# First MLP matmuls of two token groups placed between the groups of the memory attention's output projection

### What does this kernel compute?

```python
mix = ...                                            # token mixer, (2048, 1024)
xa = memory_cross_attention(...)                     # (2048, 512)
x = x + jnp.concatenate([mix, xa], axis=-1) @ w_out  # (1536, 1024)
h2 = rms_norm(x, norm_mlp_g[layer])
x = x + squared_relu_mlp(h2, mlp_w_up[layer], mlp_w_down[layer])   # 1024 -> 4096 -> 1024

def rms_norm(x, g):
    xf = x.astype(jnp.float32)
    y = xf * lax.rsqrt(jnp.mean(xf * xf, axis=-1, keepdims=True) + RMS_EPS)
    return (y * g.astype(jnp.float32)).astype(x.dtype)

def squared_relu_mlp(h, w_up, w_down):
    return jnp.square(jax.nn.relu(h @ w_up)) @ w_down
```

### Which lines change?

On TensorE, after `opx` of group 2 come the first four up blocks (j = 0 to 3) of group 0, and after `opx` of group 3 the first four of group 1; then `nm_pe` of group 3, and the rest of the first pass. The first pass goes through four blocks for all token groups and then the other four, where it went through all eight blocks of one group after the other. ScalarE's list follows, and its reciprocal root of a group now stands right behind that group's squares, where it stood behind the squares of the next group. VectorE's and GpSimd's lists are the same; no operation is added or left out.

```diff
     def up_order(hp):
         if hp == 0:
-            return [(j, g) for g in range(4) for j in range(8)]
+            return [(4 * i + j, g) for i in range(2) for g in range(4) for j in range(4)]
         return [(2 * i + jj, g) for i in range(4) for g in range(4) for jj in range(2)]
...
                 if g > 0 and o == 4:
                     nm_pe(pe, l, 1, g - 1, next_bank())
                 opx_pe(pe, l, g, o)
+            if g >= 2:
+                for j in range(4):
+                    up_pe(pe, l, 0, j, g - 2)
+        nm_pe(pe, l, 1, 3, next_bank())
         for hp in range(4):
             for n, (j, g) in enumerate(up_order(hp)):
-                if hp == 0 and n == 2:
-                    nm_pe(pe, l, 1, 3, next_bank())
+                if hp == 0 and n < 8:
+                    continue
                 up_pe(pe, l, hp, j, g)
...
         for g in range(NG):
             nm_sq_act(act, l, 1, g)
-            if g > 0:
-                nm_rs_act(act, l, 1, g - 1)
+            if g >= 2:
+                for j in range(4):
+                    up_act(act, l, 0, j, g - 2)
+            nm_rs_act(act, l, 1, g)
         for hp in range(4):
             for n, (j, g) in enumerate(up_order(hp)):
-                if hp == 0 and n == 1:
-                    nm_rs_act(act, l, 1, 3)
+                if hp == 0 and n < 8:
+                    continue
                 up_act(act, l, hp, j, g)
```

### What does the profiler show before the change?

How to read it: one execution, slowest core, us unless ns; L and a number is a source line. 1 busy time by engine, 2 the same in 40 slices (tenths; PEclk the granted TensorE clock), 3 DMA queues, 4 the chain that set the end, 5 groups by cost and what they waited for, 6 DMA issues and landing times.

```text
span 3716.2 us, 54406 instructions; the slowest of 8 cores (3700.2 to 3716.2 us)
## 1 busy us (share of the span) xinstructions
PE 3362.5 (90%) x18587; PEld 1639.8 (44%) x18920; DVE 1521.4 (41%) x2411; ACT 1822.1 (49%) x2912; POOL 663.1 (18%) x883
## 2 busy tenths in 40 slices
PE   3789889999989889999999769999997778899999
PEld 1456534444444434444445324444444444344444
DVE  3656634222466534221155476221165664431222
ACT  3667556223547565224447644234447665554222
POOL 2445401000022101000010031000024442010000
PEclk8888999999999999999999979999999999999999
DMA  6131222433220021443234403342311122132333
GB/s 136 18 46 24 30 35 35 56 47 40 41 29 13 13 26 32 57 54 38 35 69 117 90 1 46 48 61 35 40 23 24 24 27 32 23 40 35 40 40 102
DMA packets 259882, 160.05 MB, mean 43 GB/s; under 512 B 4768, under 2 KB 248736, under 8 KB 259616
## 3 DMA queue, kind: packets, MB, share of 16 engines
q0 software_dynamic: 225888, 116.24, 25.2%
q1 hardware_dynamic: 33728, 40.31, 3.5%
HBM read 255.98 MB, written 16.78 MB: 73 GB/s over the span
## 4 chain that ended last, share of the span: by engine, by line
PE 74%; ACT 9%; DVE 8%; issue 5%; POOL 2%; DMA 1%; ACTq 0%; DVEq 0%; another core or an unknown queue 0%; SPq 0%; POOLq 0%
PE ps L429 72%; DVE hT L496 2%; POOL mixT L1285 1%; DVE scr L1256 1%; ACT mixT L1144 1%; DVE mixT L1251 1%; ACT mixT L1142 1%; ACT mixT L1151 1%; DVE xT L760 1%; PE ps L1414 1%; ACT mixT L1160 1%; DVE mixT L692 1%; ACT scr L670 1%; ACT scr L673 1%; ACT mixT L1127 1%
## 5 line engine op out<-in xcount | busy, mean ns | idle before, releaser
L429 PE MATMUL ps<-hT,wslot 128*128 128x512 bf16 x6762 | 1561.4, 385 | 97.9 <-DVE mixT L692 36.9
L429 PE MATMUL ps<-mixT,wslot 128*128 128x512 bf16 (+1 forms) x4544 | 1063.0, 381 | 38.2 <-DVE xT L760 11.5
L429 PEld LDWEIGHTS ps<-hT,wslot 128*128 128x128 bf16 x6944 | 678.6, 99 | 900.4 <-issue 178.0
L820 DVE TENSOR_TENSOR xT<-ps,xT 128x512 f32<-128x512 f32 x512 | 351.9, 691 | 1189.9 <-PE ps L429 1189.9
L801 ACT ACTIVATE scr<-ps 128x512 f32<-128x512 f32 x512 | 304.9, 595 | 865.0 <-PE ps L429 862.8
L429 PEld LDWEIGHTS ps<-mixT,wslot 128*128 128x128 bf16 x4640 | 455.1, 98 | 586.1 <-issue 53.6
L429 PE MATMUL ps<-scr,wslot 128*128 128x512 bf16 (+1 forms) x1099 | 271.2, 370 | 1.2
L803 ACT ACTIVATE mixT<-scr 128x512 bf16<-128x512 f32 x384 | 242.1, 630 | 36.2 <-ACT scr L801 1.1
L416 POOL DMA_DIRECT2D wslot<-wdn x64 | 56.2, 878 | 733.6 <-PE ps L429 733.6
L416 POOL DMA_DIRECT2D wslot<-wup x64 | 56.4, 881 | 622.1 <-PE ps L429 604.7
L429 PE MATMUL ps<-scr,cstb 128*128 128x512 bf16 x443 | 139.6, 386 | 27.1 <-ACT scr L1514 8.5
(11 more groups left out here) (162 smaller groups left out, 3353.0 us busy)
## 6 DMA issues: line engine op xcount, KB each, us to landing
wslot<-wup POOLq DMA_DIRECT2D x64, 512.0 KB, 6.1
wslot<-wdn POOLq DMA_DIRECT2D x64, 512.0 KB, 5.7
wslot<-win POOLq DMA_DIRECT2D x53, 512.0 KB, 5.9
wslot<-wout POOLq DMA_DIRECT2D x24, 512.0 KB, 5.6
xT<-x SPq DMA_DIRECT2D x8, 1024.0 KB, 24.7
wslot<-wkv POOLq DMA_DIRECT2D x16, 512.0 KB, 6.2
y<-xT SPq DMA_DIRECT2D x6, 1024.0 KB, 4.2
ud<-scr SPq DMA_DIRECT2D x8, 512.0 KB, 6.4
```

Of the source, the lines that this page charges most:

```text
L429: ins = pe.e.matmul(out, a, b, start=i == 0, stop=i == len(pairs) - 1)
L820: dve.e.tensor_tensor(xT[:, o, gs(g)], ps[:, mlp_bank["dn", l, hp, o, g], :], xT[:, o, gs(g)], ALU.add).then_inc(*up("dnadd", (l, hp, o, g)))
```

### How fast was the old version?

| | |
|---|---|
| time, median of 3 (lowest to highest) | 3715.47 us (3712.14 to 3718.13) |
| the profiled execution's own time | 3717.82 us |
| its span on the slowest core (core 4) | 3716.2 us |
| spans of the other cores | 3700.2 to 3711.0 us |
| TensorE matmul busy | 3362.5 us, 90% |
| VectorE busy | 1521.4 us, 41% |
| ScalarE busy | 1822.1 us, 49% |
| GpSimd busy | 663.1 us, 18% |
| mean granted TensorE clock, core 4 | 0.971 of full speed |
| share of TensorE in the chain that ended last | 74% |

### What was predicted before the run?

VectorE was taken to set the pace in the projection, with TensorE stopping on full banks and the rest of the MLP bound by TensorE. 3715.5 - 20.7 of waits + 1.2 of new ones = 3696 us, 8 in 10 between 3689 and 3706.

### Faster or slower?

Faster: a run takes 0.56% less time than it did.

The changed kernel took 3696.27 and 3695.24 us, and its ratio to the kernel before is 0.9944 (95% interval 0.992 to 0.9968), so 20.8 us of some 3716 are saved (12 to 30 us). The profiled execution took 3696.27 us, with 3694.6 us of span on core 4.

What follows compares the result with a forecast made beforehand.

Steps and rivals of the forecast that it cites:

- full banks stopped TensorE: Output projection: VectorE needs 12.4 us a group against TensorE's 8.8, so the eight banks fill; waits of 20.7 us go.
- the weaker half: Projection's last two groups: 32 up matmuls, 7.0 us, behind each give TensorE 15.8 us against at most 12.4 on VectorE.
- The sum of the waits: Projection, four layers: 11.5 us for additions, 7.5 for the root's bank and 1.7 more, 20.7 us saved.
- the five waits on the root: TensorE's waits for the root's bank, 9.0 us listed; only four at 1.87 us, 7.5 us, were counted.
- The new wait: Before group 3 in the up pass: 7.0 us of blocks leave TensorE waiting some 0.3 us a layer, 1.2 in all.
- The way to the other side: Each layer, relu and square delay last two groups' hT some 2 us each, weights 4 us late: 3728 us; slower 0.04.

### Why was the prediction right, and where it was not?

**The main cause.** The kernel became 20.8 us faster (ratio 0.9944, interval 0.992 to 0.9968) because TensorE hardly stops any more while the memory attention's output projection runs. Over the four layers the stretch from the first sum of squares to the first down matmul fell from 342.2 to 319.5 us, by 22.7 us, with no change in the work. Most of it comes from one line on ScalarE: with the reciprocal root put right behind the squares of its own group, and nothing else changed, the kernel took 3696.48 us against 3715.76 us and the stretch lost 19.4 us.

**That full banks stopped TensorE, and that the gain is their sum: right.** The prediction was 3696 us, 3689 to 3706; measured were 3695.24 and 3696.27 us. Before, a group cost VectorE about 12.4 us (4.87 of additions, 5.39 of `hT`, 2.12 of idling for the root) while TensorE had 8.6 us of matmuls for it (8.64 us from one sum of squares to the next where no wait stands between). The prediction had 8.8 us, from 0.219 us for a matmul; matmuls of a run begin 0.216 us apart, and the 0.219 came from dividing a stretch that holds the longer record of its last matmul. Nothing hangs on that. After the change the waits for the projection's additions, the root's bank and the squares are gone from the list. That the kernel's time came out within 1 us is in part luck: in the stretch the sum was 3.2 us too small (19.5 against 22.7 us), and executions of the kernel before lie between 3712 and 3721 us.

The Trainium skill, page "Perfetto Trace Analysis", section Optimization Strategy, says that the same gap repeating on the engine that should be saturated can mean that there is no room in SBUF or PSUM for the next tile. The trace agrees: in the kernel before, the first and the last layer show the same waits for the readers of PSUM banks, 1.29, 1.87 and 1.48 us.

**What frees the banks: right that both halves do, but the weaker half stood first.** The prediction put the 32 up matmuls behind each of the last two groups first (15.8 us of TensorE work against 12.4 us on VectorE) and the removed 2.12 us of idling second, and gave neither a price of its own. Tried apart, the second is the larger. The up blocks with the root left late gave 15.5 us in the stretch (3700.4 us for the kernel, ratio 0.9957, interval 0.9938 to 0.9977); the root alone gave 19.4 us. The intervals of the two ratios overlap, but the stretch differs in each of the four layers, and the mean span of the eight cores tells the two apart: 3692.8 us with the up blocks (five executions, 3691.6 to 3693.8) and 3688.1 us with the root alone (four, 3687.1 to 3689.1), beside 3709.1 us for the kernel before. The halves overlap: 15.5 + 19.4 is 34.9, and together they bring 22.7.

The root was late because ScalarE's list had the next group's squares before it: the sum of squares was ready, and the root began 4.88 us later, after squares that themselves waited for VectorE's additions. Hence VectorE finished the additions and then stood for 2.12 us, and the root's own bank stayed taken for those 4.88 us. Which of the two filled the banks more was not tried; moving the root ends both. With the root early VectorE's group still takes 10.08 us, more than TensorE's, but eight banks bridge that for so short a stage: one wait of 0.52 us for an addition is left and one of 0.43 us for the squares. The up blocks remove these two and bring one of 0.29 us, which is their own share beside the early root: 322.8 - 319.5 = 3.3 us over four layers. In the time of the whole kernel that share is not clear of the spread: the mean span of the cores is 3687.1 us with both (two executions) and 3688.1 us with the root alone.

The same section of the Trainium skill's "Perfetto Trace Analysis" proposes to interleave stages that are limited by different engines. Here that does work, 15.5 us in the stretch, but the order of ScalarE's list gave more without it, 19.4 us.

**The sum of the waits: two terms were mis-sized.** The prediction counted 20.7 us of waits and 1.2 us of new ones, 19.5 us net; the stretch lost 22.7.

- One of the five waits on the root was left out as one too many for four layers. It does belong: it stands in the third layer's projection and measures 1.08 us, as the line below shows, in the kernel that had only the order of the first up pass changed. That kernel waits as the kernel before does, and its trace has all its matmuls in this stage; the one of the kernel before lacks some, and a missing matmul makes the wait beside it look longer by 0.22 us. The five waits are 8.6 us there, so 8.6 - 7.5 = 1.1 us were left out.

```profile
2261.06 1.02 PE L429 MATMUL ps<-mixT,wslot 128*128 128x512 bf16 x4 [1.08 <-ACT scr L487]
```

- A stop costs more than the idle time in the list. That same trace gives 11.5 + 8.6 + 1.7 = 21.8 us in 17 waits before, and the change has four of 0.29 us, 1.2 us; that is 20.6 us less, but the stretch lost 22.7. The 2.1 us between them over 17 - 4 = 13 stops are 0.16 us each. It is how the profile books a stop: a matmul is recorded with 0.38 us (its end is modelled, not measured), while in a run the next begins 0.216 us after it. So from start to start a stop costs its idle time and 0.38 - 0.216 = 0.16 us, which stand in the busy time. The lines below, from the kernel with the root alone moved, show both: 240 matmuls begin within 644.45 - 592.65 = 51.80 us, and are recorded with 51.96 us.

```profile
592.65 51.96 PE L429 MATMUL ps<-hT,wslot 128*128 128x512 bf16 x240
644.45 20.88 PE L429 MATMUL ps<-mixT,wslot 128*128 128x512 bf16 x96
```

The Trainium skill, page "TensorE: Matmul & The Clock Gate", section Single matmul latency, gives a constant of 166 ns on top of the streaming time at full clock; the trace agrees with its 0.16 us, as far as a modelled end can bear that out.

19.5 + 1.1 + 2.1 is the 22.7 us measured. The whole kernel's 20.8 us has an interval of 12 to 30 us, so the difference of 2 us to the stretch can't be placed.

**The new wait: right.** The 0.3 us a layer that the prediction set for the last group's `hT` came as 0.29 us in the second and third layer: seven us of up blocks against the root and 5.39 us of `hT`. The first and last layer show 0.51 us, which is 0.29 and one matmul missing from the trace, since their stretches are as long.

**The way to the other side did not happen.** The prediction feared that ScalarE's relu and square between squares and root would hold up the last two groups by 2 us each, and that weights would be late. In the first layer the root of both groups began 0.15 us after its sum of squares, and no weight load ends a wait of TensorE in the stretch. The order of four blocks at a time, tried alone, left the stretch at 342.2 us and the kernel at 3714.71 us (ratio 0.9996, interval 0.9985 to 1.0007): it is there for the up blocks to fit between the groups and shows no worth or cost of its own.

### What carries over to other kernels?

When an engine stops on full buffers, look first at why the one that empties them idles: here 2.12 us of idling came from a small dependent operation listed behind another group's work on a third engine, and moving it brought 19.4 of 22.7 us without touching the busy engine. Two remedies for one wait need not add up (15.5 and 19.4 us alone, 22.7 together), so try each alone before both are kept. When stops of TensorE are summed from the list of waits, add to each the part of a matmul that the profile books as busy, here 0.16 us.

### What had not been expected of the hardware

The third layer's extra wait came from a table load. That layer's token mixer ends with silu on ScalarE, and the first root after it had to load ScalarE's table first. The timeline of ScalarE and then VectorE shows it, in a kernel that had only the order of the first up pass changed and otherwise runs this stage as before:

```profile
2258.93 1.28 ACT L487 ACT_TABLE_LOAD   x1
2260.23 0.69 ACT L487 ACTIVATE scr<-ps,cst 128x512 f32<-128x512 f32 x1
```

```profile
2261.75 5.39 DVE L496 SCALAR_TENSOR_TENSOR hT<-xT,vec,scr 128x512 bf16<-128x512 f32 x8 [3.56 <-ACT scr L490]
```

VectorE idled 3.56 us instead of 2.12, and TensorE ran out of banks a group earlier. In the changed kernel the load, too, comes only after the sum of squares (ScalarE waits 3.74 us for TensorE and then loads). But there the root is done at 2249.91 + 0.63 = 2250.54, while VectorE still adds the next group's blocks until 2252.00, and `hT` follows without idling:

```profile
2247.83 1.28 ACT L487 ACT_TABLE_LOAD   x1 [3.74 <-PE ps L429]
2249.13 0.69 ACT L487 ACTIVATE scr<-ps,cst 128x512 f32<-128x512 f32 x1
2249.91 0.63 ACT L490 ACTIVATE scr<-scr 128x512 f32<-128x512 f32 x1
```

```profile
2251.31 0.69 DVE L760 TENSOR_TENSOR xT<-ps,xT 128x512 f32<-128x512 f32 x1 [0.17 <-PE ps L429]
2251.92 5.38 DVE L496 SCALAR_TENSOR_TENSOR hT<-xT,vec,scr 128x512 bf16<-128x512 f32 x8
```

So the third layer's stretch is as long as the others' (79.88 us, where it was 1.7 us longer before). The Trainium skill, page "ScalarE activation tables: per-element evaluation and per-set limits", section What a function is on this engine, gives 1283 ns for a table load; the trace agrees.

The stage also begins at different speeds. In that same kernel the second layer's first 48 matmuls of the projection took 12.59 us; in the changed kernel 47 recorded ones took 10.52. Busy times and granted clock (the figure after the five engines) around its start, for the former and then the latter:

```profile
1388.00:1394.00 6.00, 3.10 (x10) 0.88 (x9) 1.63 (x3) 3.29 (x6) 0.87 (x1) 0.75 1.17 143
1394.00:1400.00 6.00, 6.00 (x20) 2.30 (x19) 3.20 (x5) 2.47 (x4) 0.55 (x1) 0.68 0.18 24
1400.00:1406.00 6.00, 6.00 (x30) 2.74 (x28) 4.80 (x8) 2.52 (x4) 1.53 (x2) 1.00 0.01 1
```

```profile
1384.00:1390.00 6.00, 3.10 (x14) 1.12 (x13) 2.07 (x3) 3.92 (x6) 1.15 (x2) 1.00 0.98 114
1390.00:1396.00 6.00, 5.95 (x28) 2.71 (x28) 3.78 (x7) 3.16 (x6) 1.04 (x1) 1.00 0.46 61
```

In one the granted clock was 0.75 and then 0.68 of full speed for six us each, means over the 1.2 and the 2.4 GHz levels; in the other it stayed at 1.00. In both TensorE was recorded busy for 3.10 of the six us before, at the tail of the memory attention, and the waits there were much the same, so what decided stays open; the choice differs between layers of one run. It is worth up to 2 us a layer and is one reason to compare the stretch from the first sum of squares on, where the clock was 1.00 in both.
